# Quarter-array products for the last tile, paired scores, and expert rows gathered as lower and higher

## The diff under test

Five things change. The products of the 32-row tile with 512 output columns are cut into four matmuls of 128 columns, each writing another block of 32 partitions; their readers take the four blocks one by one. The scores of two heads are issued together, both banks being taken first. The u projection is cut into two halves of 272 tokens instead of 512 and 32. A token's two expert rows are sorted into the lower- and the higher-numbered; the lower are gathered from the rows of experts 0 to 14, without waiting for the last store, and added in the expert step. The final norm is one operation on VectorE.

```diff
+def tail_blocks(c, n):
+    return [(slice(DEC * (i // P), DEC * (i // P) + DEC), slice(i, i + P)) for i in range(c, c + n, P)]
...
+def scores_at(mech, g):
+    t, hd = divmod(g, HEADS[mech])
+    if mech == "diff":
+        return [(t, hd, 0), (t, hd, 1)]
+    return [(t, hd, 0), (t, hd + 1, 0)] if hd % 2 == 0 else []
...
                 b = fill(key)
                 for k in range(KC):
-                    last = nc.tensor.matmul(b[0:ROWS[t], 0:n], xT[:, k, tok(t)], w[:, k, 0:n],
-                                            start=(k == 0), stop=(k == KC - 1))
+                    if t == NT - 1 and n == 512:
+                        for part, cols in tail_blocks(0, n):
+                            last = nc.tensor.matmul(b[part, 0:P], xT[:, k, tok(t)], w[:, k, cols],
+                                                    start=(k == 0), stop=(k == KC - 1))
+                    else:
+                        last = nc.tensor.matmul(b[0:ROWS[t], 0:n], xT[:, k, tok(t)], w[:, k, 0:n],
+                                                start=(k == 0), stop=(k == KC - 1))
...
                 for f in range(4):
-                    b = fill(("u", f))
-                    if f == 0:
-                        xT_ready(0, NT - 1)
...
+                    for i in range(2):
+                        b = fill(("u", f, i))
+                        xT_ready(0, 2 if i == 0 else NT - 1)
+                        for k in range(KC):
+                            last = nc.tensor.matmul(b[:, 0:HALF], weights(S_U)[:, k, P * f:P * f + P],
+                                                    xT[:, k, HALF * i:HALF * i + HALF],
+                                                    start=(k == 0), stop=(k == KC - 1))
+                        last.then_inc(bank_filled, 1)
...
-                    for c in range(2 if mech == "diff" else 1):
-                        b = fill((mech, "s", t, hd, c))
+                    both = [(hd, c, fill((mech, "s", t, hd, c))) for t, hd, c in scores_at(mech, g)]
+                    for hd, c, b in both:
...
+            def rows_copied(dst, b, t):
+                if t < NT - 1:
+                    return nc.scalar.copy(dst, b)
+                for part, cols in tail_blocks(0, 512):
+                    last = nc.scalar.copy(dst[:, cols], b[part, 0:P])
+                return last
...
-            def step_Z(t):
-                act.wait_ge(gained, t + 1)
-                act.wait_ge(scale_ready, t + 1)
-                y = fin[0:ROWS[t], t, :]
-                nc.scalar.activation(y, y, ACT.Copy, scale=rstd[0:ROWS[t], 4, t:t + 1]).then_inc(fin_ready, 1)
...
+            def lower_rows(l):
+                for t in range(NT):
+                    dve.wait_ge(lower_in[l][t], 16)
+                    rows_added(l, t, first_y, w_lower, 2 * NT * l + t + 1)
             def step_C(l, t):
+                dve.wait_ge(higher_in[l][t], 16)
+                rows_added(l, t, second_y, w_higher, higher_added(l, t))
+            def step_Z(t):
...
+                nc.vector.scalar_tensor_tensor(out=fin[0:r, t, :], in0=h[0:r, t, :], scalar=rstd[0:r, 4, t:t + 1],
+                                               in1=gfin[0:r, :], op0=ALU.mult, op1=ALU.mult).then_inc(fin_ready, 1)
...
-            def gain(t):
...
-                gtt(fin[0:r, t, :], h[0:r, t, :], gfin[0:r, :], ALU.mult).then_inc(gained, 1)
...
+                pool.wait_ge(y_stored[l][0], 32 * (NE // 2))
+                pool.wait_ge(y_stored[l][1], 32 * (NE // 2 - 1))
                 for t in range(NT):
...
+                    rows_of_tile(l, t, first_y, 0, y_dram[l][0:CAP * (NE - 1), :], lower_in)
+                pool.wait_ge(y_stored[l][1], 32 * (NE // 2))
+                for t in range(NT):
+                    rows_of_tile(l, t, second_y, 1, y_dram[l], higher_in)
```

More of the change, by code:

```diff
@@ L19 @@
 NTOK = SEQ + DEC
+HALF = NTOK // 2
 NKEY = SEQ + PAST + DEC
@@ L74, with scores_of_step @@
 LAG = {"dsa": 2, "sb": 3, "diff": 2}
+def scores_at(mech, g):
[3 more added lines that the diff above has]
+    return [(t, hd, 0), (t, hd + 1, 0)] if hd % 2 == 0 else []
+def scores_of_step(mech, g):
+    t, hd = divmod(g, HEADS[mech])
+    return [(t, hd, c) for c in range(2 if mech == "diff" else 1)]
 def schedule():
@@ L198, in schedule, with bank_plan @@
     return placed
-def bank_plan(steps):
+def bank_plan(steps, scores_at):
     plan = []
@@ L207, in bank_plan @@
         elif kind == "u":
-            plan += [(("u", f), "act") for f in range(4)]
-            plan += [((x,), "act") for x in ("us", "hist", "pool_p", "pool_s")]
+            plan += [(("u", f, i), "act") for f in range(4) for i in range(2)]
+            plan += [((x,), "act") for x in ("hist", "pool_p", "pool_s")]
         elif kind == "P":
@@ L219, in bank_plan @@
             if g < NT * HEADS[mech]:
-                plan += [((mech, "s", *divmod(g, HEADS[mech]), c), "dve")
-                         for c in range(2 if mech == "diff" else 1)]
+                plan += [((mech, "s", t, hd, c), "dve") for t, hd, c in scores_at(mech, g)]
             if 0 <= g - LAG[mech] < NT * HEADS[mech]:
@@ L243, in stream_kernel @@
     steps = schedule()
-    plan = bank_plan(steps)
+    plan = bank_plan(steps, scores_at)
     NB = 6
@@ L248, in stream_kernel @@
     rank, last_rank = {}, {"act": 0, "dve": 0}
-    for key, who in plan:
+    for key, who in bank_plan(steps, scores_of_step):
         last_rank[who] += 1
@@ L306, in stream_kernel @@
         route = stats[:, 364:640]
+        w_lower, w_higher = route[:, 265:270], route[:, 270:275]
         r_exp = route[:, 0:25]
@@ L373, in stream_kernel @@
         most = arena[:, 9956:9957]
+        ends_c = arena[:, 10390:10400]
+        first_low, first_high, mine = (arena[:, 10400 + NT * i:10405 + NT * i] for i in range(3))
         hots = arena[:, 9990:10190].rearrange("p (c g j) -> p c g j", c=2, j=4)
@@ L458, in stream_kernel @@
         y_stored = [[sem(f"y_stored{l}{r}") for r in range(2)] for l in range(2)]
-        picked_in = [[sem(f"picked_in{l}{t}") for t in range(NT)] for l in range(2)]
+        lower_in = [[sem(f"lower_in{l}{t}") for t in range(NT)] for l in range(2)]
+        higher_in = [[sem(f"higher_in{l}{t}") for t in range(NT)] for l in range(2)]
         h_added = sem("h_added")
@@ L463, in stream_kernel @@
         mask_ready = sem("mask_ready")
-        gained = sem("gained")
         scale_ready = sem("scale_ready")
@@ L508, in prob_of, with higher_added @@
             return odd_junk if mech == "sb" and m % 3 == 2 else prob[:, m % 3 if mech == "sb" else m % 2, :]
+        def higher_added(l, t):
+            return 2 * NT * l + NT + t + 1
         def prob_turned(eng, mech, n):
@@ L578, in w_out_load @@
                       .then_inc(slot_in[slots[j]], 16)
-            w_out_load(w_out_even, OUT_EVEN, (lambda: sp.wait_ge(bank_filled, number[("us",)] + 1),
+            w_out_load(w_out_even, OUT_EVEN, (lambda: sp.wait_ge(bank_filled, number[("u", 3, 1)] + 1),
                                               lambda: None))
@@ L796, in step_u @@
                     b = fill(key)
-                    taken(pe, ("us",))
+                    taken(pe, ("u", 3, 1))
                     for f in range(4):
@@ L931, in step_y @@
                 for k in range(KC):
[L932 to L935, removed]
+                    w = weights(slots[k // 4], 4)[:, k % 4, 512 * j:512 * j + 512]
+                    if t == NT - 1:
+                        for part, cols in tail_blocks(0, 512):
+                            last = nc.tensor.matmul(b[part, 0:P], mixT[:, k, tok(t)], w[:, cols],
+                                                    start=(k == 0), stop=(k == KC - 1))
+                    else:
+                        last = nc.tensor.matmul(b[0:ROWS[t], :], mixT[:, k, tok(t)], w,
+                                                start=(k == 0), stop=(k == KC - 1))
                 last.then_inc(bank_filled, 1)
@@ L1124, in step_N @@
                 else:
-                    act.wait_ge(h_added, NT * (n - 2) + 2 * (t + 1))
+                    act.wait_ge(h_added, higher_added(n // 2 - 1, t))
                 if NT * n + t > 0:
@@ L1151, in step_P @@
                     act.wait_ge(out_rows, 16 * (2 * NT + t))
-                    read(nc.scalar.copy(rows[0:r, 0:512], b[0:r, :]))
+                    read(rows_copied(rows[0:r, 0:512], b, t))
                 elif item == "v":
@@ L1158, in step_P @@
                         if t == 0:
-                            act.wait_ge(h_added, 2 * 4)
+                            act.wait_ge(h_added, higher_added(0, 3))
                     else:
@@ L1163, in step_P @@
                         act.wait_ge(out_filled, head_no("sb", 3 if t < 4 else 4, 7) + 1)
-                    read(nc.scalar.copy(vodd[0:r, own_block(t), :], b[0:r, :]))
+                    read(rows_copied(vodd[0:r, own_block(t), :], b, t))
                 elif item == "kT":
@@ L1311, in step_u @@
                 for f in range(4):
```

(82 more changed lines are left out.)

## What the kernel has to compute

```python
# layer 0: u, q, k, v, qi, ki, wi = split(rmsnorm(h) @ w_in_even)
a_out = pool_mix(concat([pool_hist, u]), w_pool, pool_scale)     # width 512
b_out = dsa_attend(q, k, v, qi, wi, ki)                          # 8 heads of 64, selected keys
h = h + concat([a_out, b_out]) @ w_out_even
h = h + hier_moe(rmsnorm(h))
# layer 1: sq, sk, sv, dq, dk, dv = split(rmsnorm(h) @ w_in_odd)
c_out = sb_attend(sq, sk, sv)                                    # 8 heads of 64, stick-breaking
d_out = diff_attend(dq, dk, dv, lam)                             # 4 heads, two score maps of 64 each
h = h + concat([c_out, d_out]) @ w_out_odd
h = h + hier_moe(rmsnorm(h))
y = rmsnorm(h, norm_final)

def hier_moe(x):                  # one group of four by argmax, two experts of its four
    ...
    for e in range(16):
        y = y + gate[:, e:e+1] * ((silu(x @ w1[e]) * (x @ w3[e])) @ w2[e])
```

## Where the time went without the edit

| | before |
|---|---|
| median of 3 runs | 1511.06 us (1510.57 to 1515.34) |
| the profiled execution, its span | 1508.31 us, 1506.5 us |
| TensorE matmul, busy | 1349.0 us, 90% |
| VectorE, ScalarE, GpSimd, busy | 31%, 19%, 11% |
| mean granted TensorE clock | 0.915 of full speed |
| 110 to 380 us, layer 0 attention | TensorE busy 247.4 us of 270 |
| 705 to 960 us, stick-breaking attention | 242.5 us of 255 |
| 1010 to 1150 us, differential attention | 131.4 us of 140 |
| 1190 to 1455 us, experts of layer 1 | 258.7 us of 265, DMA share 0.94 |
| 1455 to 1506 us, merge and final norm | 5.4 us of 51 |

### One profiled run, no edit

The page is one execution under the profiler, slowest core; times in us unless marked ns, Lnnn a source line. Parts: engine busy times, 40 slices in busy tenths (PEclk is TensorE's granted clock), DMA queues, the critical chain, the costliest instruction groups (busy, mean ns, idle before and its releaser), DMA issues.

```text
span 1506.5 us, 31470 instructions
## 1 busy us (share of the span) xinstructions
PE 1349.0 (90%) x13871; PEld 921.2 (61%) x13871; DVE 466.6 (31%) x1125; ACT 281.8 (19%) x694; POOL 165.7 (11%) x216
## 2 busy tenths in 40 slices
PE   6999999996999999948999998989997899999970
PEld 3655445546888898924444454434554789988860
DVE  3047883223001000025345552234544101000006
ACT  2012332210000000012344431122311000000013
POOL 0033210001000000020111221110000100000004
PEclk9898889895999999978999998999987899999995
DMA  9300100008999999872000401011004999999944
GB/s 281 120 9 5 61 2 1 28 32 294 354 400 405 394 399 395 337 281 98 21 15 8 171 15 42 21 65 58 28 15 186 318 393 405 400 395 396 390 135 163
DMA packets 72920, 283.80 MB, mean 188 GB/s; under 512 B 19694, under 2 KB 23838, under 8 KB 64587
## 3 DMA queue, kind: packets, MB, share of 16 engines
q1 hardware_dynamic: 56190, 237.94, 41.2%
q0 software_dynamic: 9216, 31.11, 5.9%
q10 hardware_dynamic: 7372, 12.65, 2.4%
HBM read 257.20 MB, written 24.48 MB: 187 GB/s over the span
## 4 chain that ended last, share of the span: by engine, by line
PE 79%; DVE 8%; issue 7%; DMA 3%; POOL 2%; ACT 1%; ACTq 0%; POOLq 0%; SPq 0%; DVEq 0%
PE bank L1004 23%; PE bank L762 17%; PE bank L933 10%; PE bank L1018 6%; PE bank L1022 5%; PE bank L858 3%; PE bank L889 3%; PE bank L990 2%; PE bank L779 2%; PE bank L867 2%; DVE h L1781 1%; PE bank L942 1%; POOL slot L1920 1%; PE bank L769 1%; DVE xT L1418 1%
## 5 line engine op out<-in xcount | busy, mean ns | idle before, releaser
L1004 PE MATMUL bank<-arena,slot 128*64 128x96 f32 x8192 | 354.5, 248 | 9.7 <-issue 9.5
L1004 PEld LDWEIGHTS bank<-arena,slot 128*64 128x64 f32 x8192 | 344.8, 138 | 17.3 <-issue 14.1
L762 PE MATMUL bank<-slot,xT 128*128 128x512 f32 (+1 forms) x640 | 300.4, 626 | 0.9 <-issue 0.9
L762 PEld LDWEIGHTS bank<-slot,xT 128*128 128x128 f32 (+1 forms) x640 | 114.9, 184 | 160.5 <-issue 159.2
L1018 PE MATMUL bank<-slot,arena 128*32 128x384 f32 x1536 | 174.1, 488 | 2.2 <-ACT arena L1292 2.0
L1022 PE MATMUL bank<-slot,arena 128*32 128x128 f32 (+1 forms) x1024 | 174.0, 327 | 0.2 <-issue 0.2
L933 PE MATMUL bank<-slot,normed 128*128 128x512 f32 (+1 forms) x320 | 150.1, 626 | 0.9 <-ACT normed L1254 0.5
L1765 DVE TENSOR_TENSOR arena<-arena,bank 128x384 f32<-128x384 f32 x32 | 17.7, 554 | 358.6 <-ACT arena L1284 358.6
L1022 PEld LDWEIGHTS bank<-slot,arena 128*32 128x32 f32 x1024 | 108.9, 110 | 20.6 <-issue 1.9
L933 PEld LDWEIGHTS bank<-slot,normed 128*128 128x128 f32 (+1 forms) x320 | 57.9, 186 | 79.8 <-issue 78.7
L858 PE MATMUL bank<-arena 64*128 64x128 f32 (+4 forms) x240 | 85.6, 499 | 3.3 <-DVE stats L1529 1.6
(11 more groups left out here) (171 smaller groups left out, 1163.0 us busy)
## 6 DMA issues: line engine op xcount, KB each, us to landing
slot<-in_moe_w SPq DMA_DIRECT2D x96, 2048.0 KB, 17.5
slot<-in_w_in_odd SPq DMA_DIRECT2D x6, 2048.0 KB, 11.0
expert_rows<-arena ACTq DMA_DIRECT2D x32, 288.0 KB, 9.7
slot<-in_w_in_even SPq DMA_DIRECT2D x3, 2048.0 KB, 15.9
slot<-in_w_out_even SPq DMA_DIRECT2D x2, 2048.0 KB, 10.4
normed_rows<-slot POOLq DMA_DIRECT2D x8, 512.0 KB, 2.9
out<-arena POOLq DMA_DIRECT2D x16, 256.0 KB, 2.3
slot<-in_w_out_odd SPq DMA_DIRECT2D x2, 2048.0 KB, 8.6
```

Source lines behind the costliest of these rows:

```text
L762: last = nc.tensor.matmul(b[0:ROWS[t], 0:n], xT[:, k, tok(t)], w[:, k, 0:n], start=(k == 0), stop=(k == KC - 1))
L1004: last = nc.tensor.matmul(bank[c:c + P // 2, b, CAP * m:CAP * m + CAP], weights(w[par])[:, k, P * m + c:P * m + c + P // 2], xgT[:, par, k ...
```

## On the chip

The edit saved 5.9% of the run time.

The median fell from 1510.82 us to 1422.09 us (four runs each, 1417.57 to 1426.52 after). The ratio is 0.9408 with a 95% interval of 0.9372 to 0.9445, so some 89 us are gone.

What follows compares the result with a forecast made beforehand. TensorE was taken to set the pace where the change acts, except at the expert stages' ends. Terms of 55, 18, 4, 11 and 6 less 2 make 92 us; less a fifth to a quarter, 1440 us, between 1408 and 1472.

Steps and rivals of the forecast that it cites:

- the 32-row tile's products in four column groups: Last tile's 8 projections and 4 output products: cut in four column groups at 43 ns a record, 55 us less.
- Its rival: Quarter matmuls do not overlap; 768 records cost 248 ns each; 190 us instead of 88, 1575 in all; chance 0.03.
- Paired scores: Score matmuls in both mechanisms: two heads use both row halves, at the ratio 366 to 252 ns a record, 18 us.
- The deduction for waits: A fifth to a quarter off the 92 us: projections in attention hide heads' waits; clock lower where TensorE waits.
- the u projection: The u projection gives perhaps 4 us.
- The end: VectorE's chain at the end loses a 1.30 us addition per tile and 2.23 us operations, gains a product: about 11 us.
- The first layer's merge: The merge of the first layer gives some 6 us.
- Routing: Longer routing costs 2 us.

## Review

### Why the prediction was right, and where its sizes were off

The forecast was 1440 us, between 1408 and 1472, faster at 0.95; measured are 1422.09 us. The direction, the mechanism and the two largest parts were right; several sizes were off, some of them in opposite directions.

- **The main cause: the 32-row tile's products in four column groups.** With them alone put back to one wide matmul each the kernel took 1462.6 us, some 41 to 43 us of the 89. The forecast took 55 us off TensorE at 43 ns a record; the records took 37 ns and TensorE lost 61.5 us. Its rival, that the short matmuls would not overlap and each of the 768 records would cost 248 ns, is out: a record lasts 312 ns and costs 37. The time shows 41 to 43 us: by stage 24 to 27 us in the stick-breaking stretch, 8 to 9 and 5 to 9 around the two sets of output products, and 1.5 in layer 0's first attention stretch.
- **Paired scores.** The forecast said 18 us, from the ratio of the records in a stretch where pairs already stood side by side. With the scores alone issued head by head again the kernel took 1437.4 us, 15 to 19 us more. TensorE itself did 30.6 us less, so the saving on TensorE was under-sized: the forecast put 366 to 252 ns a record on both mechanisms, but stick-breaking went from 366 to 225 and layer 0 began from 442. That the time agrees with the 18 us is luck in part, since 12 to 16 of TensorE's 30.6 us stay hidden.
- **The deduction for waits.** The forecast took some 20 us off a sum of 92 because the projections also hide the heads' waits. The mechanism is real and larger: TensorE's products and scores fell by 92 us, and undone one by one the two parts cost 56 to 61 us. For these two parts the forecast had 73 us less a fifth to a quarter, 55 to 58; a saving that was sized too small and a deduction that was sized too small cancelled. The largest part of the loss sits between layer 0's first score and first output product, where TensorE's busy time fell from 112.4 to 96.1 us and the stretch only from 119.8 to 118.1. VectorE's key selection sets the pace there: with half its rounds left out the stretch took 99.4 us. It is not the selection alone, though: with half the rounds the two wide projections put back cost only 2.2 us, and TensorE still waited for the heads on VectorE and ScalarE.
- **The term that was mis-sized most: the u projection, 4 us in the sum, 10.1 in the trace.** The forecast gave no working for it. The sample's 64 matmul records of 32 columns took 9.34 us; folded into the halves of 272 columns they cost 1.74 us. Some 5 us of the 10 are the granted clock, by an estimate from the rows: it fell from 1.00 to 0.50 inside the narrow records and stayed there into the projection behind them, which fell from 8.79 to 7.03 us once the clock stayed at 1.00. This part was not undone alone.
- **The end.** About 11 us were forecast and 11.7 measured. The norm in one operation is the larger share: with the gain on GpSimd and the reciprocal root on ScalarE again the end took 42.5 us in place of 34.7, because GpSimd's products of 2.35 us hold VectorE's two-input operations for 2.22 us in place of 0.22. With all gathers alone put back behind the last store the end took 38.1 us.
- **The first layer's merge.** 6 us were forecast, without a working, 2.2 measured, and with all gathers put back behind the last store it took 55.6 us in place of 54.2. What the forecast left out is an order: the lower rows of all five tiles are gathered and added ahead of the first tile's second row, so the first tile has both rows 19.2 us after the start of the last record of the experts' matmuls and not 16.9 as before, or 16.0 with the gathers put back. Only the later tiles win; the last one has both rows after 47.6 us, against 49.3 before and 48.5 with the gathers put back.
- **Routing.** 2 us were forecast for the ten small operations. They end before the first expert's rows are transposed, and the stretch from the matmuls that rank the tokens (L951 before, L980 after) to those rows is about as long as before (14.8 and 14.6 us in layer 0, 14.1 and 14.8 in layer 1). What did grow is the stretch from the last output product to these matmuls, 11.3 to 14.1 us in layer 0 and 11.2 to 12.3 in layer 1. VectorE ends the norm of the tile ahead only as the short products end, and then adds eight blocks in 2.38 us where one addition of 0.68 us was left before, so the next transposed rows come 1.2 us later behind the products. In layer 0 the 16 matmul records behind them then took 3.58 us at a granted clock of 0.50, against 1.93 us at 1.00 before.

The forecast was 18 us too long. Some 6 us of that are u's size, and 3 to 4 are the deduction of a fifth to a quarter, which was also taken off u and the end, where the traces show no such loss; the rest is not assigned. The parts undone one by one (41 to 43, 15 to 19, and by their stages 4.8 and 7.8 us) and u's 10 add up to 79 to 85 of the 89 us. By whole-kernel times the gathers cost 8 to 12 us and the norm 9 to 11, which would make 84 to 94; the two sums bracket the 89, and no closer split is shown.

### What to carry to other kernels

A tile with a quarter of the rows costs a full tile's time until its output columns are spread over the four column groups; that is worth 3.2 times less of TensorE's time for it here, and most of it shows wherever TensorE sets the pace. Read each stage by itself: here the same edit gave 24 to 27 of 31 us in one stretch and 1.5 of 10 in another. Fold narrow matmuls into wider ones: at full clock a record of 32 columns with full weights cost some 110 ns here and one of 68 columns 119 ns (16 in 1.90 us), and the clock halved while the narrow ones ran.

### What was not expected of the hardware

The 32-column records with full weights took some 110 ns each at full clock, their weight loads one behind the other, against 30 ns at full clock for 128-column records spread over four column groups. The granted clock fell from 1.00 to 0.50 in the middle of them, although TensorE was busy there without a gap. Elsewhere the clock was lower where TensorE waited more: in one stretch with the same TensorE work it was 0.82 with the full selection and 0.95 with half of it, and TensorE's busy time was 96.1 and 83.4 us. So part of what a wait costs appears as longer matmuls and not as idle time.
